# Another table of places for the small items of a two-layer hybrid decoder trunk

## What was changed

The table MOVES is replaced. All items, operations, and waits stay; the numbers of steps, and the marks for order within a step, are new for nearly every kind of item. Kinds without an entry (mr and mz in the new table) keep their base place. The entries of nt are in the order of units 1 to 8 (eight a unit, four for units 6 and 7), those of na and nb four or two a unit, of nx one a unit, and those of fo of the full units 0, 1, 3, 5, 7, 8 (two a tile: eight, eight, eight, eight, four, eight). The diff, cut to some of the kinds:

```diff
--- before.py
+++ after.py
@@ -316,49 +316,46 @@
 MOVES = {
-    "lo": "7 -2<< 0<< 10 0 11 -2<< -2> 0<",
...
-    "nx": "0 -3 -2 -2>> -2 0 -12 0",
-    "na": "0 0 0 0 2 0> -1 0 -1 3> 0 0 2 0 -1 -1 -1 0 -1 1 -1 0 -8 -1 1 1 0 0",
-    "nb": "0 0 0 0 2 -1 0 0 -3 1> -1 0 2 0> 0 0 -1 -2 -2 0 0 0 -2 -1< 0>> -1> -1 -1<<",
...
-    "nt": "0 0 0 0 0 0 0 0 1 2 0 2 0 0 0 0 -1 0 0 -1 -3 0 -1 -2 0 0 0 2 0 0< 1 0 -2 -1> -1 -2 -2 -3 -1 -2 0 0 0 2>> 0 0 4 7 0 0 "
-          "-2<< -3 -1>> 0 -2 -1>>",
...
-    "as": "-2 -1 0 0 2>> 2< 1> 0> 0 1 -1 0 0 0 -1<< 0 1< 0 0 -1 0 0 0 0 1 0 -1 -1 -1 -1 3>> 5> -1<< -2 0 0 -1<< 0 0 0 -2<< -2< "
-          "-3 -2",
...
-    "fo": "-5 -4>> -4 -6<< -5 -5>> -5< -5 0 -3 -2 -4 -2 -5 0 0>> 0 -2 0 2 1 -2 1 0 -2< 0 -1 0 0 -1 -2 -3 1 -1 -3 -4 0 0 0 0>> 0 "
-          "0 13 13",
-    "mr": "2",
-    "mz": "0<",
-    "bl": "-2",
+    "lo": "11 -2< 0<< 13 0 11< -2<< 0 -1",
...
+    "nx": "-2 -3 0 0 -2 4 -13 -4<",
+    "na": "4< 0 4 0 2> 0 -2 0 -1 3 0 0 2 0 0 -1 0<< 1 -1>> 0< 0 -1 -10 -1> 1 1< 0>> 0",
+    "nb": "2 2 3 0 2 0 0 0 -3 1 -1 1 2< 0 0 -1 -1>> -1 -2 0>> -1 0 -4 -1< 0 -1 0 0",
...
+    "nt": "4> 4 2 6>> 2 4 0< 0 1<< 2 -1 1 0 0 0 1 -2 0 0 -1 -3 0 -1 -2>> 0 0 -1 3 0 0 0 0> -2 -1>> -1<< -2 -2<< -3 -1 -2 0 0<< "
+          "-1 0>> 0 0 7> 8 1 0 -2 0 0 0 0 0",
...
+    "as": "-2 -2> 1 1> 2>> 2 1 0 0 1 -1 0 0 0 -1<< 0 1 0 0 -1 0>> 0 0 0 0 0> -1 -1>> -1 -1 3>> 5 -1<< -2< 0 0 -1 0<< -1 0 -2 -2 "
+          "-3 -3>>",
...
+    "fo": "-4< -4 -5 -6<< -5 -8 -3< -5 0 -3 -3 -3 -5 -4 1 0 0>> 1 0 2<< 2 1 2 0> -7 -8 -9 -10 -8 -9< -8 -11 3 1< 0 0 -1>> 0<< 0 "
+          "0 0 0 0 5",
+    "bl": "0<<",
     "bh": "2",
 }
```

## What the kernel has to compute

```python
def hybrid_layer(x, ...):
    h = rms_norm(x, pre_w)
    proj = h @ w_in                                  # combined input projection
    za, zb, zc, zd, gate = jnp.split(proj, SPLITS, axis=-1)
    ya = rwkv7_mixer(token_shift(za, mu), ...)       # 8 heads of 64, state updated by a delta rule
    yb = swa_sink_attention(zb, sinks)               # window 128, 8 query heads, 2 key/value heads
    yc = pool_mixer(zc, pool_w, pool_scale)          # causal means over 2, 4, 8, 16 tokens
    yd = spatial_gating(zd, sgu_norm_w, sgu_w, sgu_b)# lower-triangular 128x128 per chunk
    y = jnp.concatenate([ya, yb, yc, yd], axis=-1) * jax.nn.silu(gate)
    return x + rms_norm(y @ w_out, post_w)
```

## Where the time went without the edit

| | before |
|---|---|
| time, median of 3 | 2080.83 us (2076.67 to 2108.11) |
| time of the profiled execution | 2065.75 us |
| its span, slowest core (core 2) | 2064.2 us |
| spans of the eight cores | 2036.6 to 2064.2 us |
| TensorE matmuls busy | 1744.8 us (85%) |
| VectorE / ScalarE / GpSimd busy | 1092.9 / 980.5 / 572.0 us |
| granted TensorE clock, mean | 0.964 |
| ScalarE table loads | 118, 151.4 us |
| bytes moved by DMA | 381.12 MB |

### Its profile

One profiled execution on the slowest core, in us unless ns is written; L12 is line 12 of the kernel. 1 busy time (PEld: TensorE's weight loads), 2 busy tenths in 40 slices (PEclk: granted clock), 3 DMA queues, 4 the chain that ended last, 5 costly groups with the idle time before them and its releaser, 6 DMA issues.

```text
span 2064.2 us, 51537 instructions; the slowest of 8 cores (2036.6 to 2064.2 us)
## 1 busy us (share of the span) xinstructions
PE 1744.8 (85%) x19177; PEld 950.3 (46%) x19452; DVE 1092.9 (53%) x1944; ACT 980.5 (48%) x1758; POOL 572.0 (28%) x900
## 2 busy tenths in 40 slices
PE   3788898588888889888978898799789779889997
PEld 2345444244444445445534454355536656345443
DVE  2354554545246545565657556566644455764453
ACT  3454465332257733545666335356634465533541
POOL 3321323200123310122156215443431332310230
PEclk9999999899999999999999999899989999999999
DMA  9999949958975795697278857954654974383344
GB/s 218 208 232 220 212 130 174 153 160 200 195 235 146 176 209 124 208 231 236 75 205 189 180 149 209 235 148 114 226 190 138 308 249 143 117 274 104 118 164 184
DMA packets 95907, 381.12 MB, mean 185 GB/s; under 512 B 12096, under 2 KB 12736, under 8 KB 93248
## 3 DMA queue, kind: packets, MB, share of 16 engines
q1 hardware_dynamic: 71120, 254.46, 39.5%
q0 software_dynamic: 24544, 123.35, 31.2%
HBM read 401.49 MB, written 93.32 MB: 240 GB/s over the span
## 4 chain that ended last, share of the span: by engine, by line
PE 56%; DMA 12%; issue 11%; ACT 9%; DVE 8%; POOL 3%; another core or an unknown queue 1%; DVEq 0%; SPq 0%; ACTq 0%; POOLq 0%
PE dense L850 25%; PE dense L845 12%; PE solve L876 8%; PE dense L847 3%; PE comm L876 3%; DMA sb_wbuf<-w_in_p 3%; DMA sb_wbuf<-wsc_O 2%; PE comm L806 1%; DMA out<-sb_xt 1%; DMA sb_xt<-x 1%; DMA wsc_GA<-sb_wbuf 1%; ACT L222 1%; DVE sb_tpb L1414 1%; DVE sb_PR L1439 1%; DMA sb_xt<-x_scratch_a 1%
## 5 line engine op out<-in xcount | busy, mean ns | idle before, releaser
L850 PE MATMUL dense<-sb_hT,sb_wbuf 128*128 128x512 bf16 (+3 forms) x4440 | 949.0, 362 | 80.3 <-DVE sb_vS L1391 17.4
L850 PEld LDWEIGHTS dense<-sb_hT,sb_wbuf 128*128 128x128 bf16 x4608 | 426.5, 100 | 483.8 <-issue 118.8
L845 PE MATMUL dense<-sb_wbuf,sb_yT 128*128 128x512 bf16 x1337 | 321.3, 388 | 41.6 <-DMA sb_wbuf<-wsc_O 22.2
L845 PEld LDWEIGHTS dense<-sb_wbuf,sb_yT 128*128 128x128 bf16 x1408 | 130.5, 99 | 185.9 <-issue 47.6
L1439 DVE TENSOR_TENSOR sb_PR<-solve,sb_cb 128x512 bf16<-128x512 f32 x256 | 163.1, 681 | 54.7 <-PE solve L876 54.6
L876 PE MATMUL solve<-sb_PR 64*64 64x64 bf16 (+2 forms) x5632 | 146.2, 199 | 43.1 <-ACT sb_PR L1235 16.9
L1171 ACT ACTIVATE dense<-dense 128x512 f32<-128x512 f32 x88 | 51.2, 582 | 265.3 <-DVE sb_hT L1397 260.9
L1801 POOL TENSOR_TENSOR sb_Hf<-sb_hs,sb_sC 128x256 f32<-128x256 f32 x64 | 44.6, 697 | 471.9 <-DVE sb_hs L1473 471.6
L876 PEld LDWEIGHTS solve<-sb_PR 64*64 64x64 bf16 x5632 | 126.5, 109 | 103.7 <-issue 102.7
L222 ACT ACT_TABLE_LOAD x118 | 151.4, 1283 | 3.1 <-PEq L525 1.1
L1229 ACT CAST sb_PR<-solve 128x512 bf16<-128x512 f32 x160 | 93.7, 586 | 118.5 <-PE solve L876 112.2
(11 more groups left out here) (225 smaller groups left out, 2537.9 us busy)
## 6 DMA issues: line engine op xcount, KB each, us to landing
sb_wbuf<-wsc_O SPq DMA_DIRECT2D x80, 512.0 KB
sb_wbuf<-wsc_A SPq DMA_DIRECT2D x76, 512.0 KB
sb_wbuf<-w_in_p POOLq DMA_DIRECT2D x47, 512.0 KB, 17.2
wsc_O<-w_out_p POOLq DMA_DIRECT2D x32, 512.0 KB, 12.2
sb_xt<-x SPq DMA_DIRECT2D x24, 512.0 KB, 9.1
sb_wbuf<-wsc_C SPq DMA_DIRECT2D x20, 512.0 KB
sb_wbuf<-wsc_X SPq DMA_DIRECT2D x17, 512.0 KB
sb_wbuf<-wsc_GA SPq DMA_DIRECT2D x16, 512.0 KB
```

The source lines that it names most:

```text
L845: mm = e.matmul(P[:, :], lhsT=yT[:, k, c * 128:(c + 1) * 128], rhs=wide(k), start=s_, stop=t_)
L850: mm = e.matmul(P[:, 0:m], lhsT=wt[:, k, :], rhs=hh[:, k, tn - m:tn], start=s_, stop=t_)
```

## Forecast, written ahead of the run

The prediction took TensorE to bound the kernel almost everywhere, busy 1744.8 of 2064.2 us, with only its waits movable. Its terms summed to 16 + 8 - 4 = 20 us gained, giving 2060 us, range 2030 to 2086.

## On the chip

Change in run time: +1.7%.

| | before | after |
|---|---|---|
| time, median | 2079.62 us (2076.67 to 2108.11, 4 runs) | 2130.69 us (2109.07 to 2235.78, 4 runs) |
| ratio to before | 1 | 1.0173, 95% interval 1.0106 to 1.024 |
| profiled execution | 2065.75 us | 2109.07 us |
| mean of the spans of its eight cores | 2052.2 us | 2086.2 us |
| mean granted TensorE clock of the eight cores | 0.967 | 0.959 |

The new table makes the kernel 1.7% slower. Executions in which one die ran at a clearly lower clock than the other, or which took over 1.5% more than the fastest, do not count in any ratio and, in the experiments, in any number; two of the four behind the median of after are of that kind, so the ratio is the number to go by (the two others took 2109.07 and 2120.07 us).

The account below looks back on a forecast made before the run.

Parts of the forecast that it names:

- TensorE bounds the kernel: Almost everywhere in the kernel TensorE is the bound, busy 1744.8 of 2064.2 us, and its work stays the same.
- its waits would shrink: Over the whole kernel, only TensorE's waits can move, by 16 + 8 - 4 = 20 us in sum.
- the term of 16 us: First 250 us: half of TensorE's 32.0 us wait for normalised x regained, by loading unit 1's x earlier and transposing later.
- The second step that failed: Triangular solve's waits for ScalarE's copies (16.9 us) and similar short ones shrink by some 8 us; new ones cost perhaps 4.
- The limit named beside the first term: First 200 us: DMA engines are busy 0.98 to 1.03 of the time, so TensorE may then wait for weights.
- the wait for stored output weights: TensorE's wait of 22.2 us for stored output weights is set by transfers and stays.
- the final halves of unit 5: They move about eight steps earlier; the chain runs over their stores and loads (14.17, 11.76 us), but nothing is counted.
- The way to a slower kernel that was named: Later transposes delay unit 1's projection; with new solve waits for copies, over 2% slower, 2125 us; chance 0.06.

## Review

### Why the prediction was wrong

Predicted were 2060 us (2030 to 2086) and a gain of 20 us; the kernel became 1.7% slower (ratio 1.0173, interval 1.0106 to 1.024), outside the range. The main cause is that the new order opens more waits of TensorE than it closes: on the mean of the eight cores they grew from 266.5 to 289.8 us, and the spans by 34 us. Most of this lies in the order of the small items in the middle of the kernel, from unit 1 to unit 4. With only that part new, the kernel took 1.0081 of the time before (1.0039 to 1.0123) and the cores' mean span grew by 14 us; with only that part put back in the changed kernel, 1.0043 (0.9998 to 1.0088) was left. The order in the chunks of unit 0 is the second part: alone it lengthened the cores' mean span by 8.6 us, while the time of the slowest core rose by 0.1% only (interval 0.9963 to 1.0056). The places from unit 5 on cost nothing alone. With only the chunks of unit 0 put back in the changed kernel, it took 2086.45 and 2098.55 us, the cores' mean 8.9 us over the kernel before, so that putting back either part takes most of the loss away. In the profiles, on the mean of the cores, the parts nearly add up to the whole (25.6 of 29.8 us); on the slowest core, 0.8% and 0.1% do not make 1.7%, and why the whole is worse there is open.

What the order does was followed at two places: an engine that runs its instructions in order stands at a transfer that has not landed, the copy that TensorE needs stands behind it, and the granted clock is low after the wait (0.71 and 0.76 over 20 us). How the middle's 14 us divide among its items is open; the one item tried did not make most of them.

- That TensorE bounds the kernel and that its work stays held: 19452 weight loads are in both traces. That its waits would shrink did not hold: they grew by 23 us on the mean of the cores. The prediction had no term for the clock; it fell from 0.967 to 0.959, which is at most 17 of the 34 us.
- The first step that failed is the term of 16 us: half of the 32.0 us that TensorE waits for normalised x in the first 250 us was to be regained. 29.5 of the 32.0 us lie in the first 60 us and belong to unit 0, whose items the table cannot move; they are 29.1 us after the change. Of the term, 2.5 us were within reach, and these were won: no core waits for normalised x between 60 and 250 us any more. Over the whole span this wait fell by 3.8 us on the mean of the cores (46.4 to 42.6). The rule for negative places stands in the code that was shown, and the longest single wait, 17.7 us, should have been placed in time before it was divided by two.
- The second step that failed weighs more: the waits of the solve for ScalarE's copies (16.9 us) and similar ones were to shrink by 8 us, and new ones to cost 4. On the mean of the cores the solve's wait for that copy did not change (15.2 and 15.3 us), the waits of its matmuls for all engines rose from 52.1 to 66.1 us, and all waits but those for normalised x grew by 27 us together, where the sum had a fall of 4 us. One of the new waits, 11.8 us on the slowest core, came from a VectorE instruction for the residual that stood 12.9 us in front of a transfer, ahead of the solve's copy. With the middle part new and that item moved behind the solve, the wait, 4.4 to 9.1 us on seven cores, fell to 1.4 us and its group of chunks from 30.8 to 25.5 us, and yet no gain in the kernel's time could be measured.
- The limit named beside the first term, that the transfers are full and TensorE would then wait for weights, was the right worry, taken too lightly: the sum halved a gain for it and counted no new wait. The load of x, issued two steps earlier, stood ahead of a store of weights that then took 22.51 us to land; GpSimd waited for it, VectorE for GpSimd, and TensorE 8.3 to 11.9 us on every core, which it had not done before. With that load alone put back this wait was gone, but the next group of chunks took 9 us more, and by the end of unit 0's group GD only 3.6 of 13.3 us were regained; the two times, 2104.48 and 2101.39 us, were a little under those of the changed kernel (2109.07 and 2120.07).
- That the wait for stored output weights would stay held: 8.1 us before and 10.5 us after on the mean of the cores.
- That the final halves of unit 5, eight steps earlier, would bring nothing was too careful, and this changed nothing in sum. In each run with the late places new, group GC of unit 7 was 6.7 to 7.6 us shorter on the mean of the cores, and in each with them old it was not (that it comes from these items was not tried by itself). The other late places took it back: with the late part alone new, the kernel took 2072.43 and 2061.69 us, no more than the 2078.19 us of the kernel before on that chip.
- The way to a slower kernel that was named, 2125 us by a late projection of unit 1 and by new waits of the solve, was right in its second half as far as the solve's waits for all engines go, and not for ScalarE's copies alone. The projection of unit 1 is 13 us late when it starts, but not by its transposes: all of it was lost earlier, in the groups GA to C of unit 0. That way had a chance of 0.06.

### What to carry to other kernels

A wait can be won by reordering only if the order can reach it: place the longest single wait in time, and ask of each item in it whether the change moves it, before counting a share of the sum. When an item that waits for a transfer moves by one step, list what stands behind it on the engine that waits: where every engine follows one common order, it is not the moved item that is paid for but the copy in its shadow. And one wait removed in a full stretch of transfers can come back in the next group, so compare the progress of all cores at fixed points some groups later, not the wait. A single profile of each order is not enough for that: here the same order differed by up to 7.7 us between two profiles, and the mean of the cores' spans over some eight executions showed a loss of 8.6 us that the time of the slowest core did not.

### What the runs showed of the hardware

- A program of 8 cores wanders from one profile to the next. On the mean of the cores, two profiles of the kernel before differ by up to 6.6 us at the end of a group and by 4 us at the end; two profiles of the same order on two chips differ by 7.7 us at the end of unit 3's GC; one core differs by 20 us or more (core 7: 2036.6 us in the first profile of the kernel before, 2063.0 us in the second).
- Matmul records can be missing on some cores of a trace: 19177 in the row of the slowest core before, 19452 in that of after, with 19452 weight loads in both. Each of the two profiles has two such cores. The busy time of 1744.8 us before is therefore too small, and 1799.9 us after is not 55 us more work.
- A store of 512 KB issued right behind a load of x took 22.51 us to land in a stretch in which the DMA engines were busy 1.03 of the time. On the eight cores it was 22.5 to 25.9 us, against 10.6 to 13.9 us for the stores ahead of the load; the stores of group GA that followed took 20 to 26 us too, in the kernel before as well.
